# Expert units of four 32-row tiles over two or three experts, weights loaded and released by half steps, in a hybrid MoE encoder block

### What is the reference?

```python
x = layer_norm(x, ln_in_g, ln_in_b)
h = x @ w_in                                   # [c_q | c_kv | k_rope | u]
att = mla(...)                                 # 8 heads, block-causal chunks
ssm = s5(...)                                  # complex diagonal states, GLU
mix = concatenate([rms_norm(att), rms_norm(ssm)]) @ w_o
x = layer_norm(ALPHA * x + mix, ln1_g, ln1_b)  # called x1 here
scores = sigmoid(x @ w_router)                 # 64 experts, best 4 of 8 groups,
gates = ...                                    # top 8, normalised, times 2.5
for e in range(64):                            # D 1024 -> 2 x 256 -> 1024
    hdn = silu(x @ w_gate[e]) * (x @ w_up[e])
    routed += (hdn * gates[:, e]) @ w_down[e]
shared = (silu(x @ ws_gate) * (x @ ws_up)) @ ws_down
x = layer_norm(ALPHA * x + routed + shared, ln2_g, ln2_b)
```

### What was edited?

The 31 pairs become 24 units of four tiles of 32 slots. A unit holds two experts (two tiles each, or three and one) or three (two, one, one), by a fixed plan: the experts of rank 32 and below get one tile, four get three, the rest two. The ring becomes four places of one expert each. Gate and up weights are stored on the host interleaved by halves of the eight k steps; each half is loaded by one transfer of 1 MB, has its own semaphore, and is given back after its half of the steps. The gather for the next group stands between the halves. The loop behind the units keeps the last two experts; its gate/up and down loads have their own release signals. The subtraction that makes the low part of x1 moves behind the choice of both blocks; the ranks and positions are worked out ahead of the gates, and the gather of the first group begins ahead of the tables; the transposes of the shared expert go into unit 0, its down matmuls into units 2 to 5. The loops over groups are unrolled. Semaphores of earlier stages are merged.

```diff
-XU = T * 8 // CAP + 2
+XU = T * 8 // CAP + 4
 NU = E + XU
-NUP = NU + 2
-STEPS = E // 4
-FIXED = 2
-STATIC = E // 2 - 1
+TILE, QUAD = 32, 4
+STATIC = 24
+TILES = QUAD * STATIC
+COLS = TILES + 2 * XU
+COLS_P = COLS + QUAD
+FIXED = 4
+FULLEST = 4
+RING = 4
+TURN = E - 2
 GP = 4
-GROUPS = E // (2 * GP)
-HOT = (2, 3, 28, 29, 30)
-HOT_CAP, COLD_CAP = 96, 32
+GROUPS = STATIC // GP
 KEEP, HEADS = 18944, 6208
-PAIR_W = 2 * 3 * DK * FF
+EXPERT_W = 3 * DK * FF
+HALF_W = DK * FF
+KH = DK // 2
+PAIR_W = 2 * EXPERT_W
+SHAPES = {"even": (2, 2), "full": (3, 1), "three": (2, 1, 1)}
+SHAPE_OF = (["even"] * 2 + ["three"] * 4 + ["full"] + ["three"] * 2 + ["even"] + ["three"] * 2 + ["full", "three", "full"]
+            + ["three"] * 2 + ["even"] + ["three"] * 2 + ["full", "three"] + ["even"] * 2)
...
+def unit_plan():
+
+    next_rank = {3: FIXED, 2: FIXED + FULLEST, 1: E // 2}
+    units, rank, tiles = [], [], []
+    for u, shape in enumerate(SHAPE_OF + ["even"]):
+        units.append([])
+        for many in SHAPES[shape]:
+            units[-1].append(len(rank))
+            if len(rank) < FIXED:
+                rank.append(len(rank))
+            else:
+                rank.append(next_rank[many])
+                next_rank[many] += 1
+            tiles.append(many)
+    return units, rank, tiles
+
+
+UNITS, RANK, TILES_OF = unit_plan()
+
+
+def tiles(i):
+
+    return [(e, part) for e in UNITS[i] for part in range(TILES_OF[e])]
...
+        wd_in = [sem(f"s_wd_in{s}") for s in range(RING)]
+
+        def place_w(s, part):
+
+            return ring[:, s * EXPERT_W + part * HALF_W:s * EXPERT_W + (part + 1) * HALF_W]
+
+        def gate_up_w(s, k):
+            return place_w(s, k // KH).rearrange("p (n k f) -> p n k f", n=2, k=KH)[:, :, k % KH, :]
+
+        def down_w(s, k):
+            return place_w(s, 2).rearrange("p (k n) -> p k n", k=FK)[:, k]
 
...
+            def load_gate_up(slot, expert, half):
+                sp.dma_start(place_w(slot, half), A["w_gate_up"][bass.ds(expert, 1), half].rearrange("a p w -> p (a w)")
+                             ).then_inc(wgu_in[slot][half], 16)
+
+            def load_down(slot, expert):
+                sp.dma_start(place_w(slot, 2), A["w_down"][bass.ds(expert, 1)].rearrange("a (p k) n -> p (a k n)", k=FK)
...
-            with sp.Fori(1, STEPS - 1) as s:
-                for b in range(2):
-                    refill(b, s, experts_at(4 * s + 2 * b))
-            refill(0, STEPS - 1, experts_at(2 * STATIC - 2))
+            for i in range(STATIC):
+                nexts = [e + RING for e in UNITS[i] if e + RING < TURN]
+                if nexts:
+                    experts = [expert_at(e) for e in nexts]
+                    for half in range(2):
+                        sp.wait_ge((S["up_half"], up)[half], i + 1)
+                        for e, expert in zip(nexts, experts):
+                            load_gate_up(e % RING, expert, half)
+                    sp.wait_ge(down, i + 1)
+                    for e, expert in zip(nexts, experts):
+                        load_down(e % RING, expert)
...
             with sp.Fori(0, over) as j:
-                refill(1, j + (STEPS - 1), experts_at(2 * j + E))
-
-            sp.wait_ge(up[0], STEPS)
+                experts = [expert_at(2 * j + (E + u)) for u in range(2)]
+                sp.wait_ge(S["loop_up"], j + 1)
+                for half in range(2):
+                    for u in range(2):
+                        load_gate_up((TURN + u) % RING, experts[u], half)
+                sp.wait_ge(S["loop_down"], j + 1)
+                for u in range(2):
+                    load_down((TURN + u) % RING, experts[u])
+
+            sp.wait_ge(up, STATIC)
...
+            def low_part(b):
+                dve.wait_ge(S["x_hi_ready"], b + 1)
+                tt2(x_lo[:, b], x[:, b, :].rearrange("p (q k) -> p k q", k=DK), x_hi[:, b].bitcast(F32),
+                    ALU.subtract).then_inc(S["x_lo_ready"], 1)
+
+            low_part(0)
             dve.wait_ge(S["rank_ps"], 1)
-            step(tt2(r_(2), r_(2), ps[:, 7, 0:TB * E].rearrange("p (b e) -> p b e", b=TB), ALU.add))
+            tt2(r_(2), r_(2), ps[:, 7, 0:TB * E].rearrange("p (b e) -> p b e", b=TB), ALU.add).then_inc(S["placed"], 1)
+            step(tt2(key, ps[0:E, 7, 128:129], C["bonus_col"][0:E], ALU.add))
+            step(tt2(keys, ps[0:E, 7, 192:192 + E], C["bonus"][0:E], ALU.add))
+            step(ts(ahead, keys, key, None, ALU.is_gt))
+            step(nc.vector.tensor_reduce(rank, ahead, AX.X, ALU.add))
+            ts(tile_perm, C["tile_rank"][0:E], rank, None, ALU.is_equal).then_inc(S["perm_ready"], 1)
+            ts(perm, C["rank_at"][0:E], rank, None, ALU.is_equal).then_inc(S["perm_ready"], 1)
+            dve.wait_ge(S["rt_ps"], 1)
+            nc.vector.tensor_copy(rte[:, 0, :], ps[0:E, 2, 0:T]).then_inc(S["rt_read"], 1)
+            low_part(1)
...
+            dve.wait_ge(S["sorted_ps"], 1)
+            step(tt2(ru[:, :, 0:TILES], ps[:, 3, 0:TB * TILES].rearrange("p (b e) -> p b e", b=TB),
+                     C["tile_first"].unsqueeze(1).to_broadcast([P, TB, TILES]), ALU.subtract))
+            one_hots(0, 0)
...
+            dve.wait_ge(S["sorted_ps"], 2)
+            nc.vector.tensor_copy(ids[:, 0:E], ps[0:1, 7, 384:384 + E]).then_inc(S["ids_ready"], 1)
+            dve.wait_ge(S["rt_ps"], 2)
+            nc.vector.tensor_copy(rte[:, 1, :], ps[0:E, 2, T:2 * T]).then_inc(S["rt_read"], 1)
+            dve.wait_ge(S["perm_ready"], 2)
...
+            def shared_down(q):
+
+                b, c = q // 2, q % 2
+                for k in range(FK):
+                    mm(ps[:, q, :], hT_shared[:, b, k * P:(k + 1) * P], wsd[:, k, c * 512:(c + 1) * 512],
+                       start=False, stop=False, skip_group_check=True)
...
                 for k in range(DK):
-                    for u, first, many in tiles:
-                        last = mm(ps[first:first + many, 6, :], tokens(k)[:, first:first + many],
-                                  unit_w(b, u)[0][:, :, k, :], start=(k == 0), stop=(k == DK - 1))
-                    if k == DK // 2 - 1:
...
+                    for q, (s, loads) in enumerate(slots):
+                        if k % KH == 0 and s not in [slot for slot, _ in slots[:q]]:
+                            pe.wait_ge(wgu_in[s][k // KH], 16 * loads)
+                        last = mm(ps[tile(q), 6, :], tokens(k)[:, tile(q)], gate_up_w(s, k),
+                                  start=(k == 0), stop=(k == DK - 1))
+                        if k == 0 and q == 0 and isinstance(i, int) and i == STATIC - 1:
+                            last.then_inc(S["loop_down"], 1)
+                    if k == KH - 1:
+                        last.then_inc(S["up_half"], 1)
                         if isinstance(i, int) and i == 0:
                             tables()
+                            shared_turned()
                         if combine_first:
                             combine_before()
-                last.then_inc(up[b], 1)
-                if not combine_first:
+                        elif not early:
+                            beside()
+                last.then_inc(up, 1)
+                if early:
                     beside()
+                elif not combine_first:
+                    combine_before()
...
+                    last = nc.tensor.transpose(ps[:, 7, k * P:(k + 1) * P], hb[:, b, k:FF:FK], ident)
+                if not isinstance(i, int) or i == STATIC - 2:
+                    last.then_inc(S["loop_up"], 1)
...
+                        for q, (s, loads) in enumerate(slots):
+                            if c == 0 and k == 0 and s not in [slot for slot, _ in slots[:q]]:
+                                pe.wait_ge(wd_in[s], 16 * loads)
+                            last = mm(ps[tile(q), 6 + c, :], hT[:, b, k * P + TILE * q:k * P + TILE * (q + 1)],
+                                      down_w(s, k)[:, c * 512:(c + 1) * 512], start=(k == 0), stop=(k == FK - 1))
+                    last.then_inc(S["down_left"] if c == 0 else down, 1)
...
+            def turned_table(k):
                 for b in range(TB):
                     last = mm(ps[0:E, 2, k * T + b * P:k * T + (b + 1) * P], rt[:, (2, 4)[k], b, :], ident)
-            last.then_inc(S["rt_ps"], 1)
-            shared_turned()
+                last.then_inc(S["rt_ps"], 1)
+
...
+            shared_up(1, range(1, 2))
+            pe.wait_ge(S["placed"], 1)
+            turned_table(0)
+            shared_up(1, range(2, 5))
+            pe.wait_ge(S["perm_ready"], 1)
+            sorted_table(0)
+            pe.wait_ge(S["perm_ready"], 2)
+            mm(ps[0:1, 7, 384:384 + E], C["eid"][0:E, :], order[:, 2, :]).then_inc(S["sorted_ps"], 1)
+            shared_up(1, range(5, DK))
+            pe.wait_ge(S["x_lo_ready"], 2)
+            pe.wait_ge(S["x_hi_ready"], 2)
+            part(0, 0, 0)
+            pe.wait_ge(S["gates_ready"], 1)
+            turned_table(1)
```

(148 more changed lines are left out.)

243 lines of the change are left out of this document (83 added, 160 removed).

### Where does the old version spend its time?

One profiled execution on the slowest core, in us unless ns is written; L12 is line 12 of the kernel. 1 busy time (PEld: TensorE's weight loads), 2 busy tenths in 40 slices (PEclk: granted clock), 3 DMA queues, 4 the chain that ended last, 5 costly groups with the idle time before them and its releaser, 6 DMA issues.

```text
span 677.9 us, 9308 instructions
## 1 busy us (share of the span) xinstructions
PE 634.9 (94%) x3558; PEld 317.4 (47%) x3558; DVE 256.0 (38%) x471; ACT 177.2 (26%) x309; POOL 34.1 (5%) x51
## 2 busy tenths in 40 slices
PE   2999779999999999999999999999999999999981
PEld 0477567455544444444454444445444444544340
DVE  6996683568132232232223223222322322222345
ACT  5386283041211212211121221112122111211121
POOL 3000000000000000000000000000000000000004
PEclk9999999999999999999999999999999999999996
DMA  8400899163069999999999999999999999999901
GB/s 325 183 1 2 140 415 417 47 246 127 1 273 406 417 415 422 420 422 421 421 421 422 422 422 422 422 422 422 423 420 422 419 420 423 420 421 420 410 28 62
DMA packets 34529, 223.43 MB, mean 330 GB/s; under 512 B 4208, under 2 KB 4528, under 8 KB 9520
## 3 DMA queue, kind: packets, MB, share of 16 engines
q1 hardware_dynamic: 33744, 221.64, 80.5%
q10 hardware_dynamic: 752, 1.32, 0.6%
HBM read 220.72 MB, written 1.05 MB: 327 GB/s over the span
## 4 chain that ended last, share of the span: by engine, by line
PE 87%; DVE 6%; ACT 4%; issue 1%; POOL 1%; ACTq 0%; POOLq 0%; DVEq 0%
PE ps L1230 83%; ACT keep L530 2%; PE ps L1596 1%; PE ps L1598 1%; DVE heads L800 1%; ACT heads L530 1%; DVE ring L800 1%; DVE st L807 1%; PE ps L1289 1%; POOL keep L517 1%; PE ps L1247 0%; DVE split L800 0%; ACT L530 0%; DVE ring L944 0%; DVE keep L800 0%
## 5 line engine op out<-in xcount | busy, mean ns | idle before, releaser
L1230 PE MATMUL ps<-ring,keep 128*64 128x512 f32 (+2 forms) x1940 | 368.1, 594 | 2.0 <-DVE gslot L1168 1.3
L1230 PEld LDWEIGHTS ps<-ring,keep 128*64 128x64 f32 (+2 forms) x1940 | 116.9, 131 | 231.5 <-issue 228.2
L530 ACT ACTIVATE keep<-ps 128x512 f32<-128x512 f32 (+2 forms) x125 | 67.1, 547 | 276.8 <-PE ps L1230 263.6
L530 ACT ACTIVATE ext<-ps,gslot 128x512 f32<-128x512 f32 x64 | 44.0, 687 | 146.2 <-PE ps L1230 146.2
L1174 DVE CAST split<-ext 128x1024 fp32r<-128x1024 f32 x32 | 22.2, 694 | 157.1 <-ACT ext L530 157.1
L1230 PE MATMUL ps<-split 128*128 128x512 f32 (+1 forms) x320 | 75.4, 381 | 0.0
L1230 PEld LDWEIGHTS ps<-split 128*128 128x128 f32 x320 | 52.9, 189 | 34.8 <-issue 25.7
L800 DVE TENSOR_TENSOR keep<-keep,ps 128x256 f32<-128x256 f32 x35 | 14.7, 420 | 142.4 <-ACT keep L530 141.5
L1230 PE MATMUL ps<-split,oneT 128*128 128x512 f32 x256 | 67.0, 403 | 0.9 <-DVE split L800 0.9
L1230 PEld LDWEIGHTS ps<-split,oneT 128*128 128x128 f32 x256 | 45.7, 189 | 10.3 <-DVE split L800 1.9
L492 POOL TENSOR_TENSOR keep<-split,keep 128x256 f32<-128x256 f32 x27 | 16.6, 616 | 483.5 <-PE ps L1598 368.2
(11 more groups left out here) (172 smaller groups left out, 364.0 us busy)
## 6 DMA issues: line engine op xcount, KB each, us to landing
ring<-in_w_gate SPq DMA_DIRECT2D x64, 1024.0 KB, 11.2
ring<-in_w_up SPq DMA_DIRECT2D x64, 1024.0 KB, 13.4
ring<-in_w_down SPq DMA_DIRECT2D x64, 1024.0 KB, 13.2
ring<-in_w_o SPq DMA_DIRECT2D x2, 2048.0 KB, 14.0
ring<-in_w_in SPq DMA_DIRECT2D x2, 1856.0 KB, 14.7
keep<-in_x SPq DMA_DIRECT2D x2, 512.0 KB, 6.3
ring<-in_w_glu SPq DMA_DIRECT2D x1, 1024.0 KB, 17.8
keep<-in_ws_gate SPq DMA_DIRECT2D x1, 1024.0 KB, 19.0
```

The source lines that it names most:

```text
L530: return nc.scalar.activation(out_, in_, func, **k)
L1230: return nc.tensor.matmul(o, l, r, start=start, stop=stop, **k)
```

### What were the times without the change?

| | us |
|---|---|
| median of 3 runs | 681.52 (681.15 to 681.88) |
| the profiled execution's own time | 679.82 |
| its span in the trace | 677.9 |
| PE busy | 634.9 (94%) |
| DVE busy | 256.0 (38%) |
| ACT busy | 177.2 (26%) |
| POOL busy | 34.1 (5%) |
| data moved by DMA | 223.43 MB |
| mean granted TensorE clock | 0.985 |

### What did the forecast say?

Weight traffic, not TensorE, was taken to bound the experts' stretch. Last bytes 9 us earlier (refill 12 us earlier, less 3 us of gaps) and a tail 3 us shorter gave 681.5 - 9 - 3 = 669.5 us, range 663 to 678.

### Did it help?

The edit saved 1.7% of the run time.

The changed kernel takes 670.23 us (median of 4 runs, 669.29 to 670.93) where the kernel before took 681.7 us: a ratio of 0.9829, 95% interval 0.9809 to 0.9848, or 11.5 us less. The profiled execution takes 669.29 us, its span is 667.5 us.

What follows compares the result with a forecast made beforehand.

Steps and rivals of the forecast that it cites:

- What bounds the experts' stretch: Experts' stretch, about 200 to 640 us: bound by weight traffic at 406 to 423 GB/s, though TensorE shows as busy.
- the 98 us of TensorE time: Experts' units: fewer units save TensorE about 7 x 14 = 98 us, nearly all off the path; bytes stay the same.
- Unit 0 earlier, from 181.82 to about 175 us: Ahead of the experts: subtraction (2.02 us), shared expert's 7 us and tables leave this stretch, so unit 0 starts near 175 us.
- The first refill 12 us earlier, less 3 us of gaps: Units 0 and 1: first refill near 179 instead of 190.86 us, less 3 us DMA gaps; last bytes land 9 us earlier.
- The rate, taken as 421 GB/s: Experts' weight loads: sixty experts after the first four at 421 GB/s take 448 us, ending near 640 us in the old kernel.
- The tail 3 us shorter: Behind the last bytes, 17 us before: earlier loop loads and TensorE no longer close behind take 3 us off.
- The way to a slower time, a second round of the loop: Loop behind the units: experts over capacity reload two for 15 us, ending near 685 us; slower by over 0.2%: 0.15.
- Four tiles of 32 rows as fast as two of 64: Experts' units on TensorE: implied by counting each of seven saved units at 14 us, from four-tile pairs 13.97 us apart.

### Why was the prediction right, and where its sum was not?

The prediction was 669.5 us in a range of 663 to 678; measured were 670.23 us. Direction and size were right; three terms of the sum were not, and they nearly cancelled. The main cause of the gain is that the experts begin earlier: from the transposes of x1 to the first expert matmul the kernel before takes 40.97 us and the changed one 33.76 us. These 7.2 us pass to the end one for one. With matmuls added ahead of unit 0 this stretch grew by 13.8 us and the median by 12.8 us, to 683.01 us, while the 494 us behind the first expert matmul stayed as they were within 0.5 us. The edits that make this stretch shorter were not tried without the units of four tiles, so what the units alone are worth is not shown.

**What bounds the experts' stretch.** I had said that the weights bound it and not TensorE, which showed as fully busy. That held: in the kernel before with the low parts left out of gather and combine, which took 675.57 us, TensorE was idle for 36 of 380 us and the traffic stayed at 421 GB/s. It is also why seven units fewer brought little of the 98 us of TensorE time that they save: PE's busy time fell from 634.9 to 570.4 us, and TensorE now waits for transfers.

**Unit 0 earlier, from 181.82 to about 175 us.** It began at 173.37 us. Of the 8.45 us, 1.24 had been there at the x1 transposes, where executions differ by up to 4 us anyway; 7.2 are the change's. I had foreseen 6.8. With the low parts back between the choices the stretch was 1.57 us longer, so this move is worth 1.6 us of the 7.2, less than the 2.02 us of the subtraction; that kernel took 671.58 us. The other 5.6 us belong to the shared expert's work and the order of ranks, gates and tables, not taken apart here. The rows show what left TensorE in this stretch: the shared expert's down matmuls (7.13 us in the kernel before) and its transposes (0.75 us). The rows of the kernel before:

```profile
164.26 0.75 PE L1517 MATMUL ps<-const,keep 128*128 128x128 f32 x4
...
166.48 7.13 PE L1230 MATMUL ps<-keep 128*128 128x512 f32 x16
```

The tables' matmuls did not leave the stretch, though I had written that they would; they now stand between the parts of the gather, in four pieces of 0.65 to 0.68 us.

**The first refill 12 us earlier, less 3 us of gaps.** This step failed. The refill went out 13.6 us earlier (177.23 against 190.86 us), but 5.2 of these came from releasing the first half of unit 0, and they are worth nothing that the runs can tell: with all of unit 0 released whole and everything else as changed, the kernel took 670.87 us, and TensorE's last stretch without a wait for transfers began 438.3 us behind the first expert matmul instead of 438.1. The early transfers ran dry (286 GB/s in their first 15 us against 380). Where I charged 3 us of gaps, the gaps took all that the earlier issue gave. I looked for the value of the release by halves in the wrong place. Released whole in all units, the kernel took 684.22 us, slower than before the change. The queue then empties in seven places, each at a unit of three experts that follows a unit of two. Why just there is not tested; my reading is that such a unit has only the two experts of the unit before it to refill while its own long gate/up stage runs.

**The rate, taken as 421 GB/s.** It was 426. For the 188.7 MB behind the first four experts that is 448 against 443 us, 5 us that were in no term of my sum. Their cause stays open. It is neither whole gate and up weights side by side in one tensor (681.75 us, 421 GB/s), nor the order of the transfers (681.53 us, 421 GB/s), nor a lighter TensorE (675.57 us, 421 GB/s), each tried alone in the kernel before. Nor is it the release by halves: with all units released whole the 10 us windows without a hole still show 423 to 429 GB/s. The traces narrow it further. The difference is there before any expert matmul or refill, in the early loads. The kernel before, then the changed one:

```profile
92.00:110.00 18.00, 15.73 (x99) 13.00 (x97) 13.47 (x24) 9.71 (x18) 0.00 (x0) 0.91 1.02 421
```

```profile
92.00:110.00 18.00, 16.62 (x110) 15.13 (x110) 14.66 (x28) 11.33 (x22) 0.00 (x0) 0.91 1.02 427
```

In this window all five executions of the changed plan show 426 to 428 GB/s and all four of the kernel before and its variants 420 or 421. So the difference does not need the units, the releases or the loops over groups, none of which has begun. What already differs there is, among other things, how the weights are stored and cut into transfers, by interleaved halves, and where the tensors lie in DRAM; neither was tried. The Trainium skill, in "DMA: Bandwidth & Descriptors", section "Where 436 GB/s comes from", puts the ceiling of the fabric on the SBUF side at 435 GB/s and says that for transfers between HBM and SBUF a lower limit of about 358 GB/s binds, which it works out as half of a stack's 716 GB/s. The first agrees with both rates here. The second did not bind here, where one core ran alone and held 421 and 426 GB/s over 380 us.

**The tail 3 us shorter.** This step had the wrong sign. The tail is the time from the last weights to the end. I had read its old length wrongly too: 448 us of traffic from 190.86 us on gave an end near 640 us and a tail of 17 us, but the traffic of the kernel before dies out only at 646 to 648 us, some 10 us ahead of the end of its last down matmuls, because it moved 388 GB/s and not 421 from 190 to 230 us and ran thin behind 642. In the changed kernel the traffic dies out at 632 to 634 us, about 14 us earlier, where I had put 9. The final combine begins only 10.4 us earlier (650.22 against 660.58): the tail is some 3.6 us longer. The end of the traffic and the final combine, first in the kernel before:

```profile
644.00:646.00 2.00, 2.00 (x11) 1.01 (x8) 2.00 (x2) 0.00 (x0) 0.00 (x0) 1.00 0.49 199
646.00:648.00 2.00, 2.00 (x11) 0.97 (x11) 1.97 (x2) 0.00 (x0) 0.00 (x0) 1.00 0.09 35
```

```profile
660.58 2.10 PE L1230 MATMUL ps<-split,oneT 128*128 128x512 f32 x8 [0.91 <-DVE split L800]
```

and in the changed one, with TensorE's last wait for a transfer:

```profile
603.95 3.63 PE L1218 MATMUL ps<-ring,keep 128*32 128x512 f32 x28 [1.13 <-DMA ring<-in_w_gate_up]
...
650.22 2.08 PE L1218 MATMUL ps<-split,oneT 128*128 128x512 f32 x8 [0.94 <-DVE split L797]
```

```profile
630.00:632.00 2.00, 2.00 (x24) 0.77 (x20) 1.59 (x2) 0.24 (x1) 0.00 (x0) 1.00 0.33 129
632.00:634.00 2.00, 2.00 (x17) 0.99 (x9) 2.00 (x2) 0.00 (x0) 0.00 (x0) 1.00 0.05 18
```

I had thought that TensorE would no longer be close behind. But the plan ends with two units of two experts and the loop, TensorE's last wait for a transfer ends at 603.95 us, and from there it runs alone. From the down matmuls of one unit to those of the next it takes 14.41 us (611.45 to 625.86), longer than the 13.97 us of a pair before: the combine now stands ahead of the transposes, and nothing covers the 1.38 us until `gslot`, the gates of the slots, is ready. The windows of the changed kernel show a second part:

```profile
642.00:644.00 2.00, 2.00 (x14) 0.57 (x17) 0.00 (x0) 0.60 (x1) 0.00 (x0) 0.50 0.03 8
644.00:646.00 2.00, 2.00 (x20) 0.52 (x16) 0.00 (x0) 0.23 (x1) 0.00 (x0) 0.68 0.00 0
```

The granted clock is 0.50, the lower of its two levels (1.2 GHz), at the last down matmuls; TensorE had waited 1.14 us shortly before, ahead of 639.68 us. They take 5.16 us. It recurs: four of the five profiled executions of the changed plan have it (5.13 to 5.17 us). The fifth, with unit 0 released whole, had the same wait of 1.14 us and ran these matmuls at full clock in 3.64 us. The kernel before took 3.65 us for its last down matmuls in all three profiled executions with unchanged TensorE work, also behind a wait of 1.11 us, and 5.24 us with the low parts left out. What decides it is open; 1.5 of the 3.6 us are this clock.

So the number came out near the truth partly by luck. My sum of 12 us was 6.8 for the earlier unit 0, 2.2 for the release by halves (5.2 less 3 of gaps) and 3 for the tail. Between the two profiled executions the same terms measured 8.45 (1.24 of it wandering), 0 and minus 3.6 us, and the faster traffic added 5 that I had not foreseen: some 10 of the 10.4 us by which the spans differ. The release and the tail fell 8.8 us short of what I had counted; the unforeseen 5 us paid for more than half of that.

**The way to a slower time, a second round of the loop.** If the experts had not fitted into the units, the loop would have loaded two of them again. It did not occur: the profile still shows 64 loads of down weights.

**Four tiles of 32 rows as fast as two of 64.** The sum needed this, and it held: half a gate/up stage takes 3.64 us as 32 rows of 128*32 and 3.65 us as 16 rows of 128*64. The Trainium skill, in "TensorEngine Tiling (Array Packing)", section "When to Use Tiling", names a free dimension of 32 on the left-hand side as a case for fourfold column tiling and 64 for twofold; by that rule four tiles can share the time of one. The trace agrees: eight rows of 128*32 take an estimated 0.91 us (3.64 / 4), and two rows of the full 128*128 with the same 512 columns 0.89 us (7.13 / 8, from the shared expert's down matmuls in the kernel before).

### What carries over to other kernels?

Where a long stretch is bound by a transfer queue, find the first moment at which the queue no longer runs dry and shorten the serial work ahead of it; an earlier first transfer that only runs dry sooner gives nothing. When buffers are given to larger units of work, the finest release decides whether the queue stays filled: here that release was worth 12 to 14 us over all units and nothing measurable in the first. Cut every profile at marks that the change does not touch: the length between the two marks repeated within 0.1 us where the first mark itself wandered by 4 us.

### What did the runs show of the hardware?

- Two kernels whose DMA engines were both shown as fully busy (share 1.01 between 230 and 610 us) moved 421 and 426 GB/s with the same transfers of 1 MB and 8 KB a partition. The share of busy time hides such a difference; only the GB/s show it. It was there from the first weight loads on (421 against 427 GB/s between 92 and 110 us, both at a share of 1.02), and the cause is not settled.
- In the changed kernel TensorE idles a little in each unit, and its mean granted clock between 230 and 610 us is 0.98, where the kernel before had 1.00. The traffic there was 426 GB/s with a mean clock of 0.98 as with 0.99 (unit 0 released whole), so the dips cost nothing that it shows. One dip in the tail cost 1.5 us (5.16 against 3.64 us for the same matmuls).
